# A top-k search on three engines: one block handed to VectorE in sixteen steps, mixer passes handed to GpSimd, early output units spread among the heads

## The edit

- In the sixteen steps without a mixer pass of VectorE, VectorE counts block 2 (384 columns) too, over a negated copy, and ScalarE leaves it out.
- The mixer's first tap product, its float16 highs and its lows go to GpSimd, woven into its weight splits; before, ScalarE made the tap product and the highs and VectorE the lows. The two further taps, before in one step, have a step each, and a channel tile comes every eight steps.
- VectorE no longer adds early units inside the search. Units 0 and 1 get two accumulators; units 0 to 3 are added between the counts behind the search, before the first scores; units 4 to 7 are made at heads 2, 8, 14 and 20. The scores of blocks 2 and 3 keep to one bank each, like those of blocks 0 and 1.

```diff
-MIX_EVERY, MIX_GATE, MIX_PROD, MIX_TAPS, MIX_SECOND, MIX_LOW = 7, 2, 4, 6, 7, 8
+MIX_EVERY, MIX_PROD, MIX_NEAR_TAP, MIX_FAR_TAP, MIX_SECOND = 8, 4, 5, 6, 7
+MIX_GATE_BITS = (1, 10, 18, 26)
+VECTOR_MIX_BITS = [at + MIX_EVERY * i for at in (MIX_PROD, MIX_NEAR_TAP, MIX_FAR_TAP, MIX_SECOND) for i in range(4)]
+SHARED = 2
+SHARED_BY_DVE = [bit for bit in range(SEARCH_BITS) if bit not in VECTOR_MIX_BITS]
-EARLY_BIT = 27
+EARLY_HEADS = {2: 4, 8: 5, 14: 6, 20: 7}
...
-            return ps[:, 2 + h % 2, :] if b < 2 else pair(h % 2)
+            return ps[:, 2 + h % 2, :] if b < 4 else pair(h % 2)
+        def early_pair(m):
+            return pair(m % 2 if m < EARLY_ALONE else 0)
...
-            split_section("ev_sc", 6, 2, peeled=6)
-            split_section("ev_out_a", 2, 4, words=lambda u: EARLY_KS * P)
+            def mixer_low(i):
+                pool.wait_ge(a_hi, i + 1)
+                nc.gpsimd.tensor_tensor(mix_lo[:, i, :], work[:, 1, :], mix_hi[:, i, :], ALU.subtract).then_inc(a_mix, 1)
+            def mixer_tap(i):
+                pool.wait_ge(a_prod, i + 2)
+                nc.gpsimd.tensor_scalar(work[:, 2, :], work[:, 1, :], vec[:, VEC_AT["sc_conv"] + 8 + i:VEC_AT["sc_conv"] + 9 + i], None,
+                                        ALU.mult).then_inc(a_tap, 1)
+            def mixer_high(i):
+                pool.wait_ge(a_f, i + 3)
+                nc.gpsimd.tensor_scalar(mix_hi[:, i, :], work[:, 1, :], 1.0, 1.0, ALU.mult, ALU.mult).then_inc(a_hi, 1)
+                mixer_low(i)
+            for u in range(12):
+                split_ring(unit0["ev_sc"] + u, u, 1024, ring0["ev_sc"] + u if u >= 2 else None)
+                if u >= 3 and u % 3 == 0:
+                    mixer_tap(u // 3 - 1)
+                if u >= 3 and u % 3 == 1:
+                    mixer_high(u // 3 - 1)
+            split_ring(unit0["ev_out_a"], 0, EARLY_KS * P, ring0["ev_out_a"])
+            mixer_tap(3)
+            split_ring(unit0["ev_out_a"] + 1, 1, EARLY_KS * P, ring0["ev_out_a"] + 1)
+            mixer_high(3)
...
                 if m == 0:
                     pe.wait_ge(a_f, 5)
+                elif m == 1:
+                    pe.wait_ge(a_cg, 5)
                 else:
-                    pe.wait_ge(early_added, EARLY0 + m)
+                    pe.wait_ge(early_added, EARLY0 + (m - 1 if m < EARLY_ALONE else m))
...
+            pe.wait_ge(early_added, EARLY0 + EARLY_ALONE)
             scores(0)
...
-                if n % 2 == 0 and n // 2 < KT - EARLY_ALONE:
-                    early_unit(EARLY_ALONE + n // 2)
+                if n in EARLY_HEADS:
+                    early_unit(EARLY_HEADS[n])
...
                 for b in ACT_GROUPS[0]:
-                    last = sign_count(b)
+                    if b != SHARED or bit not in SHARED_BY_DVE:
+                        last = sign_count(b)
...
+            def count_shared():
+                return V.tensor_scalar(flags[shared][0], score_negated, srch[:, S_CAND, shared:shared + 1], None, ALU.is_le,
+                                       ALU.add, accum_out=srch[:, S_COUNT, shared:shared + 1])
...
+                by_dve = bit in SHARED_BY_DVE
+                if by_dve:
+                    counted_shared = step_(count_shared())
                 for c, b in enumerate(BY_DVE):
                     last = count(S_CAND, b, c)
...
-                took = step_(take(early_cols))
+                if by_dve:
+                    dve.wait_ge(top_step, counted_shared)
+                took = step_(take(early_cols, S_V if by_dve else S_BACK))
...
                 search_bit(bit, lambda: mixer_part(bit))
+            mixer_second(3)
             resolve_limits()
-            attend(0, 2)
-            add_early(4)
+            add_early(0)
             count_part(S_TRY, 0)
-            attend(2, 4)
-            add_early(5)
+            add_early(1)
             count_part(S_TRY, 1)
             resolve_take()
-            attend(4, 6)
-            add_early(6)
-            count_part(S_BACK, 0, ALU.is_gt)
-            attend(6, 8)
-            add_early(7)
-            count_part(S_BACK, 1, ALU.is_gt)
-            resolve_room()
-            rank(2)
-            attend(8, HEADS * NB + 2)
+            add_early(2)
+            add_early(3)
+            attend(0, 2)
+            dve.wait_ge(a_mix, 4)
+            count_part(S_BACK, 0, ALU.is_gt, last=1)
+            attend(2, 4)
+            add_early(4)
+            count_part(S_BACK, 1, ALU.is_gt, last=1)
+            resolve_room()
+            attend(4, 6)
+            rank(2)
+            attend(6, 10)
+            add_early(5)
+            attend(10, 16)
+            add_early(6)
+            attend(16, 22)
+            add_early(7)
+            attend(22, HEADS * NB + 2)
```

More of the change, by code:

```diff
@@ L185, in build @@
         att = view(21536, [2, T])
+        score_negated = att[:, 1, 512:512 + P * (SHARED + 1)]
         pT_hi = stat[:, 0, :].bitcast(F16).rearrange("p (a b) -> p a b", a=2)
@@ L977, in _ @@
             pool.sem_inc(w_split, len(TW_BY_POOL))
-            split_section("ev_sc", 6, 2, peeled=6)
-            split_section("ev_out_a", 2, 4, words=lambda u: EARLY_KS * P)
+            def mixer_low(i):
[19 more added lines that the diff above has]
+            mixer_high(3)
+            with pool.Fori(0, 3) as i:
+                for u in range(2):
+                    split_ring(unit0["ev_out_a"] + 2 + u + i * 2, u, EARLY_KS * P, ring0["ev_out_a"] + 2 + u + i * 2)
             for b in range(2, NB):
@@ L1660, in early_unit @@
                     pe.wait_ge(a_f, 5)
+                elif m == 1:
+                    pe.wait_ge(a_cg, 5)
                 else:
-                    pe.wait_ge(early_added, EARLY0 + m)
+                    pe.wait_ge(early_added, EARLY0 + (m - 1 if m < EARLY_ALONE else m))
                 pe.wait_ge(w_split, unit0["ev_out_a"] + m + 1)
-                three_pass(m % 2, EARLY_KS, mix_hi, mix_lo, 0, pair(0), True, True).then_inc(unit_done, 1)
+                three_pass(m % 2, EARLY_KS, mix_hi, mix_lo, 0, early_pair(m), True, True).then_inc(unit_done, 1)
             def scores(n):
@@ L1670, in scores @@
                     pe.wait_ge(masked_max, n - 1)
-                if n == 2 * HEADS:
+                if n == 4 * HEADS:
                     pe.wait_ge(early_added, EARLY0 + KT)
@@ L1955, in mixer_gate @@
                 A(work[:, 0, :], pair(3 * i % 4), ACT.Copy, scale=W_UNSCALE).then_inc(a_cg, 1)
[L1957 to L1964, removed]
             def sign_count(b):
@@ L1969, in sign_count @@
                          accum_out=srch[:, S_COUNT, c:c + 1])
[L1971 to L1974, removed]
             for bit in range(SEARCH_BITS):
@@ L1984, in _ @@
                 last.then_inc(act_counted, 1)
-                mixer_part(bit, MIX_SECOND, mixer_high)
-                mixer_part(bit, MIX_GATE, mixer_gate)
-                mixer_part(bit, MIX_PROD, mixer_tap)
+                if bit in MIX_GATE_BITS:
+                    mixer_gate(MIX_GATE_BITS.index(bit))
             def evict(b, h):
@@ L2603, in _ @@
             acols, allc = slice(ND, NS), slice(0, NS)
+            shared = SEARCH.index(SHARED)
             def count(row, b, c, op=ALU.is_ge, last=0):
@@ L2621, in search_begin @@
                 ts_(ins)
+                V.tensor_scalar(score_negated, score[SHARED][:], -1.0, None, ALU.mult)
                 for c, b in enumerate(SEARCH):
@@ L2632, in search_begin, with take @@
                 V.tensor_scalar(srch_i[:, S_CAND, allc], srch_i[:, S_V, allc], 1 << 30, None, ALU.bitwise_or).then_inc(cand_ready, 1)
+                dve.wait_ge(cand_ready, 1)
+                ts_(V.tensor_copy(srch[:, S_V, allc], srch[:, S_BACK, allc]))
+                ts_(V.memset(srch[:, S_V, shared:shared + 1], TOPK - 0.5))
                 ts_(V.tensor_scalar(srch_i[:, S_TRY, allc], srch[:, S_NEG, allc], -2.0, 3.0, ALU.mult, ALU.add))
             early_cols, late_cols = slice(ND + len(ACT_GROUPS[1]), NS), slice(0, ND + len(ACT_GROUPS[1]))
-            def take(cols):
-                return V.tensor_tensor(srch_i[:, S_TAKE, cols], srch[:, S_COUNT, cols], srch[:, S_BACK, cols], ALU.is_ge)
+            def take(cols, back=S_BACK):
+                return V.tensor_tensor(srch_i[:, S_TAKE, cols], srch[:, S_COUNT, cols], srch[:, back, cols], ALU.is_ge)
+            def count_shared():
+                return V.tensor_scalar(flags[shared][0], score_negated, srch[:, S_CAND, shared:shared + 1], None, ALU.is_le,
+                                       ALU.add, accum_out=srch[:, S_COUNT, shared:shared + 1])
             def next_candidates(bit, cols):
@@ L2684, in resolve_limits, with count_part @@
                 ts_(V.copy_predicated(back, neg, near))
-            def count_part(row, part, op=ALU.is_ge):
+            def count_part(row, part, op=ALU.is_ge, last=0):
                 for c in range(3 * part, 3 * part + 3):
-                    ins = count(row, SEARCH[c], c, op, last=1)
```

(19 more changed lines are left out.)

## The computation

```python
p = h @ w_in                                     # 1024 x 1024 by 1024 x 2500
sc, q, k, v, iq, ik, iw = jnp.split(p, EVEN_SPLIT, axis=-1)
bg, cg, hv = jnp.split(sc, 3, axis=-1)
ya = bg * causal_dwconv(cg * hv, conv_w)         # mixer: 512 channels, 3 taps
...
isc = jax.nn.relu(jnp.einsum('bqhd,bsd->bhqs', iqb, ik))
isc = jnp.einsum('bhqs,bqh->bqs', isc, iwb)
_, idx = lax.top_k(jnp.where(causal[None], isc, -jnp.inf), topk)   # topk = 256
# softmax attention of 8 heads over the keys idx -> yb
return jnp.concatenate([ya, yb], axis=-1) @ w_out
```

## Where the time went without the edit

| | |
|---|---|
| time, median of 3 | 2160.55 us (2159.86 to 2162.41) |
| the profiled execution: time, span | 2160.83 us, 2159.1 us |
| busy: TensorE, VectorE, ScalarE, GpSimd | 95%, 64%, 51%, 51% |
| search steps, first to last | 148.06 to 292.24 us |
| TensorE busy in 200-260, 260-320, 320-460 us | 60.0, 41.9, 110.5 us |
| VectorE busy in the same | 51.1, 48.3, 113.1 us |
| ScalarE busy in the same | 55.9, 31.0, 89.5 us |
| TensorE's granted clock in 260-280, 280-300, 300-320 us | 0.83, 1.00, 0.87 |

### One profiled run, no edit

One profiled execution on the slowest core, in us unless ns is written; L12 is line 12 of the kernel. 1 busy time (PEld: TensorE's weight loads), 2 busy tenths in 40 slices (PEclk: granted clock), 3 DMA queues, 4 the chain that ended last, 5 costly groups with the idle time before them and its releaser, 6 DMA issues. The chain is left out here.

```text
span 2159.1 us, 30031 instructions
## 1 busy us (share of the span) xinstructions
PE 2061.6 (95%) x11390; PEld 1005.8 (47%) x11390; DVE 1380.4 (64%) x1992; ACT 1099.8 (51%) x1655; POOL 1098.5 (51%) x843
## 2 busy tenths in 40 slices
PE   8989977889999999999999999989999999999998
PEld 5544435654444444444444445655444444444444
DVE  7788888858675575575554036685867467467552
ACT  6468947635664564555323224443566466465520
POOL 6014324225667767756584023513486866766642
PEclk9999989999999999999999999999999999999999
DMA  5001100002112212212231011102121221211212
GB/s 180 17 11 49 35 27 2 14 27 61 56 49 69 59 49 68 59 47 64 65 112 52 0 30 35 45 7 64 39 59 44 74 59 44 68 55 49 59 44 93
DMA packets 186493, 110.20 MB, mean 51 GB/s; under 512 B 4351, under 2 KB 180902, under 8 KB 186358
## 3 DMA queue, kind: packets, MB, share of 16 engines
q1 hardware_dynamic: 185894, 107.00, 16.6%
q0 software_dynamic: 464, 1.39, 0.2%
HBM read 104.18 MB, written 4.19 MB: 50 GB/s over the span
## 5 line engine op out<-in xcount | busy, mean ns | idle before, releaser
L1277 PE MATMUL ps<-arena 128*128 128x512 f16 x2712 | 594.0, 379 | 3.9 <-DVE ps L2869 2.5
L1277 PEld LDWEIGHTS ps<-arena 128*128 128x128 f16 x2712 | 264.8, 98 | 326.6 <-DVE ps L2869 5.5
L1277 PE MATMUL ps<-h_hi,arena 128*128 128x512 f16 x1216 | 371.8, 381 | 4.6 <-DVE arena L2960 4.0
L805 POOL TENSOR_SCALAR w_scaled<-stage 128x1024 f32<-128x1024 f32 (+4 forms) x82 | 80.2, 978 | 575.6 <-PE ps L1136 410.3
L2878 DVE SCALAR_TENSOR_TENSOR work<-ps,fvec,work 128x1023 f32<-128x1023 f32 (+1 forms) x176 | 221.7, 1279 | 21.8 <-ACT work L2046 18.7
L1277 PE MATMUL ps<-h_lo,arena 128*128 128x512 f16 x608 | 231.9, 381 | 0.0
L1277 PEld LDWEIGHTS ps<-h_hi,arena 128*128 128x128 f16 x1216 | 119.4, 98 | 151.4 <-issue 7.7
L1136 PE MATMUL ps<-arena 128*128 128x512 f16 x708 | 157.1, 383 | 15.1 <-DVE xT L2747 12.8
L859 POOL TENSOR_TENSOR w_scaled<-stage 128x512 f32<-128x512 f32 (+2 forms) x62 | 70.0, 1129 | 194.4 <-ACT stage L1767 194.2
L1767 ACT ACTIVATE stage<-stage 128x2048 f32<-128x2048 f32 (+2 forms) x62 | 104.6, 1686 | 112.8 <-DMA stage<-in_ffn_w_up_dram 97.1
L1136 PE MATMUL ps<-h_hi,arena 128*128 128x512 f16 x576 | 149.9, 381 | 1.7 <-ACT small L1949 1.7
(11 more groups left out here) (382 smaller groups left out, 3844.5 us busy)
## 6 DMA issues: line engine op xcount, KB each, us to landing
stage<-in_ffn_w_up_dram SPq DMA_DIRECT2D x84, 512.0 KB, 3.8
stage<-in_ffn_w_down_dram SPq DMA_DIRECT2D x48, 384.0 KB, 3.2
stage<-in_od_w_in_dram SPq DMA_DIRECT2D x20, 512.0 KB, 3.8
stage<-in_ev_w_in_dram SPq DMA_DIRECT2D x12, 512.0 KB, 3.8
arena<-in_x_dram SPq DMA_DIRECT2D x8, 512.0 KB, 5.9
stage<-in_ffn_w_down_dram SPq DMA_DIRECT2D x16, 256.0 KB, 2.7
out_dram<-arena SPq DMA_DIRECT2D x8, 512.0 KB, 3.0
stage<-in_od_w_out_dram SPq DMA_DIRECT2D x12, 256.0 KB, 2.7
```

Source lines behind the costliest of these rows:

```text
L805: nc.gpsimd.tensor_scalar(scaled, src, W_SCALE, 1.0, ALU.mult, ALU.mult).then_inc(w_parts, 1)
L1277: last = mm(ps[:, bank, :], left, b[:, k, :], start=(fresh and k == 0 and pss == 0), stop=(k == nk - 1 and pss == 2), skip_group_check=True)
```

## Forecast, written ahead of the run

The prediction took VectorE and ScalarE to bound the kernel in turns from 148 to about 458 us. From 2160.5 us, 6 won in the search and 12 lost behind it gave roughly 2165.5 us, range 2150 to 2178.

## Timing with the edit

New time over old: 1.0023, so close to no change.

The changed kernel takes 2167.55 us (median of 13 runs, 2166.0 to 2169.55); the kernel before, timed again beside it, takes 2162.38 us (13 runs). The ratio is 1.0023, 95% interval 1.0016 to 1.0031: 5 us slower.

What follows compares the result with a forecast made beforehand.

Steps and rivals of the forecast that it cites:

- the sign: Whole kernel: slower 0.47, within 0.2% 0.2, faster 0.33; forecast time 2165.5 us.
- two terms: Whole kernel: 6 us won in the search, 12 us lost behind it, from 2160.5 to roughly 2165.5 us.
- 9.4, 8.8 and 9 us: Search: savings from sixteen steps without block 2, eight mixer passes leaving ScalarE, and four early adds leaving.
- 260: Search: its end in us, instead of 292, if the three savings were left alone.
- 25 to 30 us of open loss: Search: cost of eleven weight splits and the mixer's new GpSimd passes stopping VectorE's small operations, no longer hidden in slack.
- The 25.9 us from the last candidate to head 8: Behind the search, kernel before: this stretch holds four adds of 1.2 us and a 1.3 us wait for TensorE.
- The search then ends near 285: 6 us won.: Search: its end near 285 us after savings and open losses, 6 us won.
- The four early adds: Last four search steps: the adds stretch them by about 9 us, which goes when they leave.
- A shared step fills VectorE; the slack of 1.3 us goes.: Shared search steps: VectorE's counts and small operations, against 3.1 us on ScalarE, use up 1.3 us slack per step.
- GpSimd's new passes would cost in the open.: Search: passes start as VectorE reaches its small operations; with eleven weight splits they cost some 25 to 30 us.
- Together 12 us lost: Behind the search: adds 4.7 us more, one mixer pass 1.2, and VectorE's waits for three early units between heads.
- The rival, that half of the loss stays hidden, the search ends near 270 us and the time falls to 2152,: Search: GpSimd's blocks fall into VectorE's counts; about 2152 us. No chance of its own; faster overall 0.33.

## Looking back

### Why the prediction was right

**The main cause.** Putting the early units' adds behind the search made the kernel slower. With that part of the change alone the kernel took 2169.67 us against 2162.19 (ratio 1.0038, interval 1.0025 to 1.0051), no less than the 1.0023 of the whole change; by the medians of the ratios the rest of the change brings back about 3 us. Before, the eight units and their adds were a chain of TensorE and VectorE, from 279.32 to 311.76 us an add every 5.4 to 5.6 us, and its first half ran beside the last four search steps. Those steps took 24.7 us with the adds and, in that run, 17.6 without: four units cost the search 7 us. Behind the search and among the heads, VectorE waits for TensorE instead: the waits of adds behind the search grow from 2.1 to 10.8 us, and the last add moves from 311.76 to 342.91.

With the late units put together among the first heads instead, the kernel took 2163.50 us (ratio 1.0009), so spreading them over heads 8 to 24 was about 3 us of the loss.

**Right: the sign, and that the sum is of two terms. The closeness is luck.** The forecast was 2165.5 us and 0.2% slower, from a gain in the search that is smaller than what is put behind it; 2167.55 came, for that reason. But the search won 12.8 us where 6 were forecast, and what lies behind it lost 19.0 where 12 were forecast. Two errors of 7 us cancelled.

The sums were loose as well. Taking 9.4, 8.8 and 9 us from 292.2 leaves 265 and not 260; with the same 25 to 30 us of open loss the search would have ended at 290 to 295, with next to nothing won. An end at 285 is 7 us won and not 6, and 2160.5 - 6 + 12 is 2166.5. The 25.9 us from the last candidate to head 8 count from the start of that operation; from its end, as here, they are 25.1.

- *"The search then ends near 285: 6 us won."* It ended at 279.5. The term that was off is the open loss to GpSimd, together with the 260 that it was added to. The four early adds were worth 7.0 us and not 9, by the kernel with that part alone. Against 265, the loss left open was 14 us, not 25 to 30. VectorE's small search operations took 31 us longer than their 0.16 us each, against 25 before: the hold is as large as forecast, but most of it was there before, and much of it stayed hidden. Nor does work taken off ScalarE come back one for one: about 23 us less of it made the search of the kernel before 1.9 us shorter.
- *"A shared step fills VectorE; the slack of 1.3 us goes."* Right. ScalarE's waits for candidates rose from 7.2 to 19.7 us, and with the count handed back the search ended only 2.6 us later although ScalarE had 9.4 us more to do.
- *"GpSimd's new passes would cost in the open."* They cost the search a little and are not the cause of the result. With the taps alone back on ScalarE the search was 3.1 us shorter and the ratio 1.0023 as before; with all the passes back on ScalarE and VectorE the search was 3.6 us longer and the ratio 1.0020. One way they cost was not foreseen: they delayed GpSimd's weight splits, and TensorE waited 1.75, 2.61 and 0.93 us for them. The weight splits collide with VectorE by themselves.
- *"Together 12 us lost"* behind the search: 19.0 were. The adds and the mixer pass came as priced. The three waits for early units among the heads were 4.26, 3.10 and 0.76 us, 8.1 in sum where 6.6 were forecast. Not foreseen at all: the small operations that turn candidates into limits took 4.5 us instead of 1.4, since GpSimd's last high and low, released by the product just before them, ran at the same time (one operation of 0.17 us took 1.97 and ended at 283.97; GpSimd's low ended at 283.94). With the passes off GpSimd the same operations took 1.3 us again.
- *The rival, that half of the loss stays hidden, the search ends near 270 us and the time falls to 2152,* did not happen: the search's end lies between the two forecasts, and the time rose.

**What stays open.** The shared search with the early units left where they were was not run; its worth of about 3 us is the difference of two ratios whose intervals overlap. Of the 12.8 us won in the search, 7.0 go with the four adds and 2.6 with the shared count, each by one run; where the rest comes from is not separated. Nor is the share of TensorE's clock in the loss among the heads.

### What to carry to other kernels

Before shortening a stage, list what hides beneath it: work that stretched the search by 7 us cost 16.6 behind it with that part of the change alone, because two engines then took turns and each waited for the other. A busy engine with slack in each step may be paced by a third one; cut the suspected engine's work without replacing it once, and see whether the period moves, before building a new division of labour. And where an engine's work is moved, look at what starts by its semaphore: here the moved passes began just when the receiver's small operations did.

### What the hardware showed that was not expected

- In the kernel before, the search kept TensorE's period although no wait of VectorE or ScalarE was ended by TensorE from the first step to 262 us: 31.08 us for seven steps, three units of 10.36 us. Each unit's end releases a weight split on GpSimd, and the split holds VectorE's small operations until it ends; the step starts 0.25 us later. With 23 us less work on ScalarE the period was 31.07. The period is not fixed: in the changed kernel, where GpSimd put tap passes ahead of its splits and TensorE waited for them, eight steps took 33.85 us, and 31.56 and 31.08 with the taps back on ScalarE.
- The hold works both ways: GpSimd's 2.13 us subtraction took 3.10 when a 1.27 us VectorE pass with two operands in SBUF had started 0.15 us before it. VectorE's counts over one operand kept their 0.87 us beside GpSimd throughout.
- An early unit made after a pause of TensorE was dear. The windows of all engines of the kernel after (window, its length, then busy us of PE, PEld, DVE, ACT, POOL, the granted clock, DMA share, GB/s):

```profile
302.00:307.00 5.00, 1.76 (x18) 1.04 (x15) 3.83 (x7) 0.28 (x1) 1.89 (x3) 1.00 0.03 3
307.00:312.00 5.00, 3.29 (x23) 2.17 (x24) 4.04 (x20) 2.70 (x13) 0.00 (x0) 0.55 0.21 65
312.00:317.00 5.00, 5.00 (x22) 2.16 (x21) 0.84 (x4) 1.30 (x5) 0.00 (x0) 0.77 0.00 0
```

TensorE had waited 3.9 us for VectorE; then the granted clock was 0.55, near the lower of its two levels (1.2 of 2.4 GHz), and in the next window 0.77. The unit at 312.09 took 5.16 us, the one at 299.08, at a clock of 1.00, had taken 4.05. By this comparison about 1.1 us, a quarter of VectorE's wait of 4.26 us, is the clock (an estimate).
